# Computing every residual half of the weights on VectorE in an 8-core encoder block

## The edit

`dve_columns` returns all 2048 columns for every unit. VectorE then computes 99 whole residuals, at the same calls of `lo` in its program; GpSimd computes none, and its calls of `lo` issue nothing. TensorE waits for VectorE's semaphore alone.

```diff
 def dve_columns(u):
 
-    kind = UNITS[u][0]
-    if UNITS[u] in (("q", 1, 1), ("bc", 0)) or kind == "x" and UNITS[u][2] == 0:
-        return SHARED
-    if kind in ("x", "bc", "k", "v", "mem") or kind == "wb" and UNITS[u][1] < GROUPS - 1 and UNITS[u][2] == 0:
-        return UW
-    if kind in ("q", "z"):
-        return 0 if UNITS[u][-1] == 1 else UW
-    return SHARED
+    return UW
```

## The program it belongs to

```
u = rms_norm(x, norm_mix);  proj = u @ w_in
q, k, v, z, xbc, dt, gates = split(proj)
y_attn = windowed_gqa(q, k, v, sink) @ w_br_attn          # |t-s| <= 128, ALiBi, sink logit
y_ssm  = ssd_branch(xbc, z, dt, ...) @ w_br_ssm           # conv of 5 taps, two chunked scans, gated rms_norm
x = x + (sig(gA) * y_attn + sig(gB) * y_ssm) @ w_out
x = x + cross_attention(x, mem, ...)                      # 4 heads, 256 memory tokens
x = x + swiglu_ffn(x, ...)                                # hidden 2816
y = rms_norm(x, norm_final)
```

## Baseline

| | |
|---|---|
| median of 3 runs | 626.25 us (624.33 to 638.51) |
| profiled execution, span of the slowest core (7) | 621.0 us (cores: 608.2 to 621.0) |
| TensorE busy | 547.7 us (88%) |
| VectorE busy | 443.1 us (71%) |
| ScalarE busy | 353.4 us (57%) |
| GpSimd busy | 348.7 us (56%) |
| HBM read, core 7 | 116.43 MB |
| granted TensorE clock, core 7 / core 0 | 0.916 / 0.959 |

### Its profile

How to read it: one execution, slowest core, us unless ns; L and a number is a source line. 1 busy time by engine, 2 the same in 40 slices (tenths; PEclk the granted TensorE clock), 3 DMA queues, 4 the chain that set the end, 5 groups by cost and what they waited for, 6 DMA issues and landing times.

```text
span 621.0 us, 6906 instructions; the slowest of 8 cores (608.2 to 621.0 us)
## 1 busy us (share of the span) xinstructions
PE 547.7 (88%) x2611; PEld 440.2 (71%) x2611; DVE 443.1 (71%) x448; ACT 353.4 (57%) x408; POOL 348.7 (56%) x233
## 2 busy tenths in 40 slices
PE   1997879977999799996899989999989988999995
PEld 0675667765778668785687779887778966777774
DVE  3779968799579958797869687625675386556755
ACT  4656366453655354455536864635565576767763
POOL 2646164767455733655545632115657185999993
PEclk9998989979888768886879979999999998999999
DMA  8923933139032903095438973235779369999980
GB/s 223 322 100 135 272 135 80 59 94 308 13 127 74 312 21 136 0 216 190 142 101 260 329 252 121 84 102 188 271 242 281 142 219 306 327 345 348 346 306 34
DMA packets 18385, 117.44 MB, mean 189 GB/s; under 512 B 2160, under 2 KB 2480, under 8 KB 5552
## 3 DMA queue, kind: packets, MB, share of 16 engines
q1 hardware_dynamic: 18352, 117.00, 58.3%
HBM read 116.43 MB, written 0.56 MB: 188 GB/s over the span
## 4 chain that ended last, share of the span: by engine, by line
PE 39%; DVE 27%; DMA 17%; ACT 6%; POOL 5%; issue 4%; SPq 0%; DVEq 0%; ACTq 0%; POOLq 0%
PE ps L374 11%; PE ps L378 10%; PE ps L377 10%; DMA tokens<-w_all_dram 10%; DVE work L1562 8%; DVE ring L355 4%; DMA ring<-w_all_dram 3%; DVE work L1603 3%; ACT w_hi L336 2%; ACT work L948 2%; DVE work L1580 2%; PE ps L791 2%; DMA work<-x_t_dram 2%; PE ps L570 2%; POOL tokens L355 1%
## 5 line engine op out<-in xcount | busy, mean ns | idle before, releaser
L355 POOL TENSOR_TENSOR ring<-ring,w_hi 128x704 fp32r<-128x704 f32 (+1 forms) x65 | 182.4, 2818 | 135.0 <-ACT w_hi L336 134.9
L355 DVE TENSOR_TENSOR ring<-ring,w_hi 128x1344 fp32r<-128x1344 f32 (+1 forms) x78 | 159.1, 2046 | 68.1 <-ACT w_hi L336 67.9
L336 ACT ACTIVATE w_hi<-ring 128x2048 fp32r<-128x2048 f32 x83 | 158.8, 1915 | 62.3 <-DMA ring<-w_all_dram 36.7
L374 PE MATMUL ps<-tokens,w_hi 128*128 128x512 f32 (+2 forms) x272 | 110.5, 406 | 21.5 <-DVE tokens L1460 14.6
L1562 DVE SCALAR_TENSOR_TENSOR work<-work,taps,work 128x512 f32<-128x512 f32 (+1 forms) x96 | 91.0, 948 | 29.8 <-ACT work L948 27.1
L377 PE MATMUL ps<-tokens,w_hi 128*128 128x512 f32 (+2 forms) x272 | 104.0, 382 | 0.0
L378 PE MATMUL ps<-tokens,ring 128*128 128x512 f32 (+2 forms) x272 | 103.5, 381 | 0.0
L374 PEld LDWEIGHTS ps<-tokens,w_hi 128*128 128x128 f32 x272 | 58.4, 215 | 34.5 <-issue 25.6
L1349 POOL TENSOR_TENSOR work<-work,gates 128x512 f32<-128x512 f32 (+1 forms) x24 | 32.1, 1340 | 87.8 <-ACT work L948 79.7
L374 PE MATMUL ps<-w_hi,work 128*128 128x512 f32 x164 | 68.0, 415 | 8.5 <-POOL tokens L355 3.2
L374 PE MATMUL ps<-w_hi,tokens 128*128 128x256 f32 (+1 forms) x168 | 61.9, 369 | 9.9 <-DVE ring L355 8.8
(11 more groups left out here) (198 smaller groups left out, 934.0 us busy)
## 6 DMA issues: line engine op xcount, KB each, us to landing
ring<-w_all_dram SPq DMA_DIRECT2D x83, 1024.0 KB, 9.1
tokens<-w_all_dram SPq DMA_DIRECT2D x16, 1024.0 KB, 19.3
work<-sums_dram SPq DMA_DIRECT2D x8, 512.0 KB, 5.8
work<-x_t_dram SPq DMA_DIRECT2D x4, 512.0 KB, 11.1
gain_ssm<-g_ssm_dram SPq DMA_DIRECT2D x1, 1024.0 KB, 10.5
ring<-mem_dram SPq DMA_DIRECT2D x1, 1024.0 KB, 7.6
work<-reach_dram SPq DMA_DIRECT2D x1, 576.0 KB, 22.5
work<-g_mem_dram SPq DMA_DIRECT2D x1, 512.0 KB, 8.1
```

The costliest lines, as they stand in the source:

```text
L336: act.activation(m.w_hi[:, u % NR_HI], m.raw[SLOT[u]], ACT.Copy).then_inc(sem["w_hi_ready"], 1)
L355: eng.tensor_tensor(m.w_lo[SLOT[u]][:, c], m.raw[SLOT[u]][:, c], m.w_hi[:, u % NR_HI, c].bitcast(F32), ALU.subtract).then_inc(sem["w_lo_po ...
L374: mm = pe.matmul(out, l_hi, r_hi, start=start, stop=False)
```

## Expected

No engine is full; TensorE waits for VectorE, which GpSimd's residuals stop where both read two SBUF tensors. Waits of 3.3 + 1.8 + 5 + 1.5 + 3.3 = 14.9 us plus 2 for the clock, from 626.25, give 609 us; range 600 to 621.

## On the chip

Faster: a run takes 3.6% less time than it did.

The changed kernel takes 603.73 us (median of 4 runs, 602.47 to 604.94); the kernel before, on the same chip in the same rounds, 625.29 us. The ratio is 0.9644, with a 95% interval of 0.9610 to 0.9678: 21.6 us less, where 17 were forecast. The sign, the order of size and the range were right, the size was 5 us short.

The account below looks back on a forecast made before the run.

Parts of the forecast that it names:

- (a): First query product, at the start: taps shorten, but the second unit now queues on VectorE; gain 3.3 us.
- (b): Copy of the sums, at the start: its wait nearly vanishes, z's second unit follows on VectorE; gain 1.8 us.
- (c): Three group ends: additions and taps shorten, z's second unit is added on VectorE; 3 x 1.6, taken as 5 us.
- (d): Value unit's residual behind the decay steps: TensorE's wait of 4.07 us becomes about 2.6; gain 1.5 us.
- (e): Remaining waits, feed-forward stage included: units ready 0.77 us earlier; gain 3.3 us, between 0.8 and 5.7.
- (f): Granted clock at the group ends and start: may recover as waits shrink; 2 us taken, bounds 0 and 8.
- rival 3: Larger gain: the clock is regained in full, 22.9 us, about 603 us; chance 0.12.
- rival 2: Smaller gain: the chain re-forms on ScalarE, GpSimd's padding or TensorE; 7.3 us, about 618 us; chance 0.25.
- Rival 1: Slower: VectorE's own order becomes the path, 14.2 us added before a waiting TensorE; 640 us; chance 0.06.

## Review

### Why the prediction was right or wrong

The mechanism, residuals on GpSimd that hold VectorE, was right; what it was worth was read on one core, and on a disturbed one. Step by step:

(a), (b): 5.1 us of waits forecast for the start; the idle time there went down by 5.0 us (5.4 on the six cores), and three of the waits came out near what was worked out: 0.98 us where 1.1 was expected for the second unit, 0.23 and 1.91 where 2.0. That the sum fits so well is in part luck: the wait of 2.13 us at 60.51, up from 0.29, is in no term. The taps took 3.97 us, not 3.6. The stage became 7.6 us shorter; the other 2.6 is busy time, with the time lost by the clock there going from 4.7 to 1.1 us.

(c): 5 us of waits forecast for three group ends, and here the step failed as it was put. The stage is 6.1 us shorter (5.0 on the six cores), so the size looks right, but only 1.4 us of that is idle time (3.2 on the six cores). The sum gave VectorE's time straight to TensorE. The trace shows the next group's first unit late by a transfer instead (7.08 us of ScalarE's time for it), since SyncE's order ties it to the masks of the group before. ScalarE had waited for it before the change too (7.51 us on core 0), while VectorE was still busy with its stretched steps. Undoing that tie gave 2.0 us of idle time back on the same chip, and 3.4 us of the stage. The prediction said that the issue of the DMAs slides with TensorE, which was true of slots and not of this load.

(d): 1.5 us forecast; on core 7 the wait went from 4.07 to 3.37, so 0.7. But 4.07 is the disturbed cores' number: on the six others the wait was 6.2 us, with decay steps of 8.3 us that took 5.5 afterwards, and the gain is 2.8 (core 0 before):

```profile
301.54 8.31 DVE L1580 SCALAR_TENSOR_TENSOR work<-work,sums 128x128 f32<-128x128 f32 x8
...
312.10 0.58 PE L374 MATMUL ps<-w_hi,tokens 128*128 128x256 f32 x1 [6.20 <-DVE ring L355]
```

The rest of the wait is VectorE's order. With the residual ahead of the decay steps the unit no longer holds TensorE, and the stage is 5.1 us shorter.

(e): 3.3 us forecast, 4.1 found behind the memory rows, 0.6 to 1.0 of it idle time. The experiments confirm the place and the cause (5.6 us back with the split, 5.2 with idle reads). Where it lies was forecast only in part. TensorE's waits for residuals behind the memory rows went from 4.9 us to 2.9 in the mean over the cores, 2.0 where 3.3 were forecast, and ahead of them they grew from 13.8 to 18.5, with VectorE as the only releaser. Why the same matmuls are counted 3.0 us less busy in this stage, with the time lost by the clock down by only 0.7, the records don't settle.

(f): 2 us forecast for the clock, with 8 as the bound. This is the term that was mis-sized. The busy time of the same matmuls fell by 11.8 us (7.8 on the six cores) and the time lost by the granted clock by 17.3 us in all, 9.7 of it in the groups (10.8 and 4.7 on the six). The changed kernel again had 524.6 us of busy time, against 523.1 and, before, 534.9. The 0.67 and 0.81 of the earlier trace rows are core 7's alone. On the six undisturbed cores the stretch ahead of the group end had a clock of 0.92 to 1.00, and the end itself 0.78 to 1.00, 0.84 in the mean. At the same point of the work, 9 us earlier, the changed kernel's cores have 0.85 to 1.00, 0.95 in the mean. One row of each, core 3 before and core 2 after:

```profile
210.00:233.00 23.00, 18.41 (x63) 13.23 (x62) 15.82 (x17) 11.96 (x17) 11.63 (x13) 0.78 0.55 202
...
201.00:224.00 23.00, 19.62 (x73) 14.74 (x72) 13.37 (x14) 12.64 (x18) 8.19 (x9) 0.85 0.57 199
```

Terms (a) to (e), 14.9 us as waits, are 8.4 to 10.4 us of idle time; what they lack, and more, came as busy time. So it is rival 3's time, 603 us, though not its working, which had all 14.9 us of waits as well: that the time hits it is luck. (The terms of rival 2, 7.3 us, make 619 us, not 618.) That the clock follows the waits is what these profiles suggest and no run isolates: the two half changes and the idle writes, on another chip, had 536 to 541 us of busy time.

Rival 1 fell: nothing of VectorE's new order kept line 1596 long, though its own order does hold TensorE at 60.51 and 84.21 us, and at 207.02 with the unit issued ahead of the sums, 1.6 to 2.1 us each. Rival 2's condition held in part: the chain did re-form, on a transfer. The padding stayed held as before; its six-column pieces wait for a whole VectorE instruction (GpSimd, then VectorE, changed kernel; then the wait of TensorE behind it):

```profile
120.04 4.03 POOL L1357 TENSOR_TENSOR work<-work,con 128x6 f32<-128x6 f32 x4
...
120.43 2.28 DVE L348 TENSOR_TENSOR ring<-ring,w_hi 128x2048 fp32r<-128x2048 f32 x1
...
125.45 1.09 PE L610 MATMUL ps<-con,work 128*128 128x128 f32 x4 [3.84 <-ACT work L941]
```

Four such pieces take 0.67 us when VectorE doesn't hold them.

Of what the profile was to show, GpSimd's busy time came at 126 us (120 said), VectorE's at 447 (445), the residuals at 2.3 and line 1596 at 0.7 us. The rule of the Trainium skill (Perfetto Trace Analysis, Optimizing Scalar/DVE Operations) on cutting instructions in parts, weighed in the prediction, would have made the kernel slower by this change; the 76 cuts alone cost 9.9 us, so for a cut between VectorE and GpSimd the measurement speaks against it.

### What to carry to other kernels

Where two engines share a job, read one piece of it with the other engine idle before counting the second engine as help: here 1344 and 704 columns on two took 3.05 us, 2048 columns on one took 2.28. Busy time that vanishes when work moves was holding, not work. Read a wait on several cores before pricing it: on the slowest one, where the clock was disturbed, the value unit's wait was 4.07 us, on the six others 6.2. When a long step in front of a chain becomes short, look at once at what is issued behind a wait in the DMA order and at what stands behind slow steps on the relieved engine; two moves of that kind, found in the profile after, gave another 1.3% (0.9517 on one chip against 0.9644 on another). Price the clock as a term of its own, with both ends from the rows.

### What the runs showed of the hardware

- A GpSimd instruction that reads and a VectorE instruction with two SBUF inputs hold each other in both directions: an addition of 0.69 us took 4.54 behind a residual on GpSimd, and 320 columns on GpSimd took 2.67 us each between residuals on VectorE, 0.87 alone. GpSimd's writes of zeros, at 0.37 us, left a residual beside them at 2.29 us, and VectorE's steps with one input in SBUF and one in PSUM kept their 0.48 and 0.41 us beside GpSimd's reading.
- The clock can give about as much as the waits: on the six undisturbed cores 10.8 us less were lost by the granted clock, with 10.4 us less idle time and 7.8 us less busy time of the same matmuls. One matmul of 512 columns follows the next after 0.43 us at the lower of the two levels (1.2 GHz, changed kernel at 209.1 us) and 0.24 us at the upper (2.4 GHz, same place with the unit issued ahead of the sums).
